# Encoder layer: where the LRU half products stand among the attention steps

## What was changed

Before, a step ran two quarters or none: two at qt 1 and 2 of each unit (head 0: long unit only), and two in each of the last two steps. After, one quarter goes into each of four steps and none into the fifth, from step 5 on for 90 steps; the fifth step holds ScalarE's copy of the half. So 18 halves instead of 16 are done during attention: tile 8 goes from `WHOLE` to `HALF`, its sum goes through DRAM as those of tiles 0 to 7 do, and tiles 9, 10 and 11 stay whole, at places 3, 6 and 8 of the output stage. The last copy and two of the stores' places move accordingly.

```diff
-        SEQ = [0, 1, 2, 8, 9, 3, 10, 4, 11, 5, 6, 7]
-        WHOLE = [SEQ.index(t) for t in range(8, NT)]
+        SEQ = [0, 1, 2, 9, 3, 4, 10, 5, 11, 6, 7, 8]
+        WHOLE = [SEQ.index(t) for t in range(9, NT)]
...
-        SECOND = {"h_in0": ("hp_in0", 16 * 4),
+        SECOND = {"h_in0": ("hp_in0", 16 * 5),
...
+        FIRST_FILL, HALF_STEPS = 5, 5
+
         def fill_count(n):
 
-            blk, head, u, qt = STEPS[n]
-            if n >= NSTEP - 2:
-                return 2
-            if head == 0:
-                return 2 if u and qt in (1, 2) else 0
-            return 2 if qt in (1, 2) else 0
+            return int(n >= FIRST_FILL and (n - FIRST_FILL) % HALF_STEPS < LC and n < FIRST_FILL + HALF_STEPS * IN_STEPS)
...
         def half_out_at(n):
 
-            blk, head, u, qt = STEPS[n]
-            return u and qt == 5 if head == 0 else qt == (5 if u else 3)
+            return FIRST_FILL <= n < FIRST_FILL + HALF_STEPS * IN_STEPS and (n - FIRST_FILL) % HALF_STEPS == LC
...
-        IN_STEPS = 16
+        IN_STEPS = 18
...
             load_x_again(0)
-            store_hp(IN_STEPS - 3)
             store_o(0, HEADS // 2 - 1)
...
             load_x_again(1)
-            load_mf(10)
...
-            half_out(IN_STEPS - 1)
```

## The program it belongs to

```python
def run_trunk(x, p, ...):
    u = rms_norm(h, g_norm[l])
    z = jnp.einsum('bsd,dc->bsc', u, w_in[l])
    ...
    o_att = diff_attention(q, k, v, q_norm[l], k_norm[l], lam, sub_norm[l], lam_init, rel_bias)
    o_lru = rg_lru_branch(xr, conv_w[l], conv_b[l], w_a[l], b_a[l], w_x[l], b_x[l], lru_lambda[l])
    mix = jnp.concatenate([o_att * jax.nn.silu(g_att), o_lru * jax.nn.silu(g_lru)], axis=-1)
    h = h + jnp.einsum('bsc,cd->bsd', mix, w_out[l])
    e = jnp.einsum('bsp,pd->bsd', p[l], w_ple[l]) * jax.nn.sigmoid(
        jnp.einsum('bsd,de->bse', h, w_pg[l]))
    h = h + rms_norm(e, g_ple[l])
```

## Where the time went without the edit

| | before |
|---|---|
| time, median of 3 | 1018.02 us (1017.96 to 1018.74) |
| the profiled execution: time, span | 1017.48 us, 1015.7 us |
| busy: TensorE, VectorE, ScalarE, GpSimd | 986.6, 676.8, 637.7, 483.8 us |
| granted TensorE clock | 0.998 of full speed |
| 500 to 700 us (attention), busy: TensorE, VectorE, ScalarE | 191.5, 193.7, 189.9 us |
| 508 to 738 us: TensorE waits on VectorE for a score bank | 9.3 us, 18 times |
| 508 to 738 us: VectorE waits on TensorE for scores | 2.7 us, 10 times |

### Its profile

The page is one execution under the profiler, slowest core; times in us unless marked ns, Lnnn a source line. Parts: engine busy times, 40 slices in busy tenths (PEclk is TensorE's granted clock), DMA queues, the critical chain, the costliest instruction groups (busy, mean ns, idle before and its releaser), DMA issues.

```text
span 1015.7 us, 15666 instructions
## 1 busy us (share of the span) xinstructions
PE 986.6 (97%) x5714; PEld 781.4 (77%) x5714; DVE 676.8 (67%) x1122; ACT 637.7 (63%) x1051; POOL 483.8 (48%) x396
## 2 busy tenths in 40 slices
PE   8999999999999999999999999999998999999996
PEld 7867777777788888878777777777777888888885
DVE  5745958493583350479999999999958664444444
ACT  6748485845642131569999999999947553444442
POOL 1163243626557550155677677666641116554451
PEclk9999999999999999999999999999999999999999
DMA  9751543323255536849878478353258672122222
GB/s 341 274 153 37 176 150 104 120 83 134 63 168 166 168 101 181 242 127 220 222 205 201 106 200 208 84 156 126 60 178 306 211 260 94 56 80 91 76 76 80
DMA packets 107308, 154.55 MB, mean 152 GB/s; under 512 B 10328, under 2 KB 69592, under 8 KB 107096
## 3 DMA queue, kind: packets, MB, share of 16 engines
q1 hardware_dynamic: 107088, 153.55, 50.2%
q10 hardware_dynamic: 144, 0.00, 0.0%
HBM read 104.17 MB, written 46.20 MB: 148 GB/s over the span
## 4 chain that ended last, share of the span: by engine, by line
PE 73%; DVE 15%; issue 7%; DMA 2%; ACT 2%; SPq 1%; POOL 0%; DVEq 0%; ACTq 0%; POOLq 0%
DVE E_ L1925 10%; PE b_ps L2234 6%; PE b_ps L2372 6%; PE b_ps L2374 6%; PE b_ps L2373 6%; PE b_ps L2236 6%; PE b_ps L2235 6%; PE o_ps L2429 3%; PE s_ps L2385 3%; PE w_ps L2346 3%; PE uT_ps L2309 2%; PE left_ps L2563 2%; PE left_ps L2560 2%; PE left_ps L2562 2%; DVE ratio L1934 2%
## 5 line engine op out<-in xcount | busy, mean ns | idle before, releaser
L1925 DVE CUSTOM_DVE_ANT_0 E_<-s_ps,bias 128x1024 f32<-128x1024 f32 (+1 forms) x184 | 188.2, 1057 | 10.0 <-PE s_ps L2385 9.8
L1398 ACT ACTIVATE E_<-E_,nmax 128x1024 f32<-128x1024 f32 (+1 forms) x184 | 186.5, 1018 | 13.2 <-DVE nmax L1925 13.2
L1097 POOL TENSOR_TENSOR E_<-E_,ratio 128x576 f32<-128x576 f32 (+3 forms) x92 | 84.7, 920 | 92.6 <-DVE E_ L1941 92.6
L1100 POOL TENSOR_TENSOR E_<-E_ 128x576 f32<-128x576 f32 (+3 forms) x92 | 103.7, 1127 | 7.2
L2236 PE MATMUL b_ps<-u_hi,wA_lo 128*128 128x512 f32 x256 | 99.8, 390 | 0.0
L2385 PE MATMUL s_ps<-KL,QL 128*128 128x512 f32 x256 | 88.6, 430 | 8.2 <-DVE nmax L1925 8.0
L1413 ACT ACTIVATE WT<-w_ps 128x1024 f32<-128x1024 f32 (+1 forms) x96 | 83.5, 870 | 5.9 <-PE w_ps L2346 5.5
L2234 PE MATMUL b_ps<-u_hi,wA_hi 128*128 128x512 f32 x216 | 85.6, 396 | 0.0
L2346 PE MATMUL w_ps<-ident,E_ 128*128 128x128 f32 x624 | 83.5, 273 | 2.1 <-ACT WT L1413 2.0
L2346 PEld LDWEIGHTS w_ps<-ident,E_ 128*128 128x128 f32 x624 | 72.5, 140 | 15.2 <-issue 6.3
L2235 PE MATMUL b_ps<-u_lo,wA_hi 128*128 128x512 f32 x216 | 84.1, 389 | 0.0
(11 more groups left out here) (347 smaller groups left out, 2585.5 us busy)
## 6 DMA issues: line engine op xcount, KB each, us to landing
QL<-qk_t SPq DMA_DIRECT2D x32, 256.0 KB, 7.2
KL<-qk_t SPq DMA_DIRECT2D x32, 256.0 KB, 8.6
bias<-line_d SPq DMA_DIRECT2D x8, 960.0 KB, 11.7
x_sb<-in_x SPq DMA_DIRECT2D x12, 512.0 KB, 9.2
z_ch<-z_stage SPq DMA_DIRECT2D x24, 256.0 KB, 2.4
qk_t<-qh SPq DMA_DIRECT2D x24, 256.0 KB, 2.3
qk_t<-ql SPq DMA_DIRECT2D x24, 256.0 KB, 2.8
mf<-mix_t SPq DMA_DIRECT2D x24, 256.0 KB, 5.3
```

What stands on the lines that cost most here:

```text
L1100: gp.tensor_tensor(one, one, two, ALU.add).then_inc(w_gp, 1)
L1398: act.activation(e, e, ACT.Exp, bias=nmax[:, n % 5, c:c + 1], scale=-1.0, accum_out=sums[:, n % 5, c:c + 1]).then_inc(e_done, 1)
L1925: dve.tensor_tensor_reduce(weights_at(n)[:, c, 0:n_tok], s_ps[:, c, 0:n_tok], b[:, ::-1], -1.0, 3e38, ALU.add, ALU.min, nmax[:, n % 5, c:c ...
```

## Forecast, written ahead of the run

The prediction took TensorE's fixed program order, with scores behind quarters around head changes, to bound attention, and TensorE the output stage. Terms +17.5, -5.5 and -1.5 us sum to +10.5 us: 1028 us, range 1013 to 1036.

## On the chip

Change in run time: +1.3%.

The changed kernel takes 1031.22 us (median, 1030.49 to 1031.84) beside 1017.99 us for the kernel before: ratio 1.0131, 95% interval 1.0115 to 1.0147. It is slower, as forecast, 3 us above the forecast 1028 us and inside the range.

A forecast was written before the change was run, and what follows sets the result against it.

The forecast's parts named there:

- Attention longer by 17.5 us, from 2.5 us at each of seven passages: Attention, around each change of head: added quarters delay the scores by 2.5 us at each of seven passages, +17.5 us.
- The size of one passage: Six steps around a head change: 4.8 quarters take 3.6 us, less 0.40 idle and 0.12 slack some 3.0; 2.5 taken.
- the strongest rival: Attention: the four-step lead absorbs the quarters, only the output stage's saving counts, 1012 us; faster by over 0.2% had 0.16.
- What the other steps give back: Attention steps relieved of quarters: VectorE sets the pace there, so the relief buys nearly nothing.
- The output stage shorter by 5.5 us: Output stage, TensorE busy 20.00 of 20.00 us: the ninth tile's eight quarters leave it, -5.5 us.
- 1.5 us saved between the last scores and the output stage: Between last scores and output stage: two quarters fewer are run there, -1.5 us.

## Looking back

### Why the prediction was right, and which of its steps missed

**The main cause.** The change is 13 us slower because quarters of the LRU half products (three 128x512 matmuls each), one to a step, now stand in the last five steps of a head and the first step of the next. In these six steps, called a passage here, TensorE had next to no idle time (0.40 us from 507.60 to 519.15 us) and VectorE takes each score tile almost as soon as it is there. With the new placement alone and the tiles as before the kernel took 1036.75 us against 1018.45; with the ninth tile's LRU half moved into attention alone, and no quarter in those steps, 1014.23 us. These two parts nearly add up: +18.3 - 4.2 = +14.1 us, and the change measured +13.2. With only the long unit's pairs of quarters moved into those steps, unsplit and with no matmul more, the kernel took 1034.56 us.

**Attention longer by 17.5 us, from 2.5 us at each of seven passages: right.** The first to last scores of the long unit grew from 304.1 to 321.6 us. The mechanism held too. Where a passage scores the short unit, TensorE worked through scores, turn and values in 2.69 us, VectorE's steps were 2.07 and 2.08 us long (509.46, 511.53, 513.61) as it caught up, and a quarter makes TensorE's step 3.26 us. TensorE's program has the next scores behind the quarter, so the delay reaches VectorE, whose wait for scores grew by 15.2 us. This is the rule of the Trainium skill, "TensorE: Matmul & The Clock Gate", section "Step-by-step: what each phase is for", that only weight loads are pulled ahead and matmuls stay in program order; the traces agree, as the next scores start only behind the quarter's last matmul, 0.80 us after the quarter's start (511.00 - 510.20). The program makes the scores four steps ahead of the step that uses them, but this lead did not help: it is a fixed order, and TensorE can get ahead of VectorE only by the two score tiles that `s_ps` holds. That the lead absorbs the quarters was the strongest rival, with 1012 us, and it fell.

**The size of one passage: right in sum, by luck, from two errors.** The prediction took 4.8 quarters a passage at 0.74 us each, 3.6 us, and took off 1.1 us: 0.5 us of slack that it had read and the rest by feel. The count holds: 33 quarters in seven passages are 4.7. Both other terms were too large. A quarter alone behind the values takes 0.80 us, but the scores behind it are followed 0.23 us after their start and not 0.34 us, so it made its step only 0.57 to 0.70 us longer (3.25 and 3.26 us instead of 2.61, 2.69 and 2.56). For 4.7 quarters that is 2.7 to 3.3 us, of which 2.5 us were measured, so the passage absorbed 0.2 to 0.8 us and not 1.1. Four quarters in the passage shown cost 2.25 us, and only the first of them met the idle 0.40 us. With one pair moved into the middle of each passage attention grew by 9.8 us, 1.4 us a passage, nearly the whole pair of 1.51 us. What the other steps give back was forecast as nearly nothing. No run measured it by itself; eight quarters added to such steps made attention 0.5 us longer.

**The output stage shorter by 5.5 us: right in direction, 0.3 us too large.** It shrank by 5.2 us in the change and by 4.3 us in the kernel that moves the ninth tile without touching the passages. The step took TensorE as busy all the time there. In the first 35 us of the stage it waits for the normalised output of attention, 3.6 us before, 3.8 us in the change and 3.9 us in the kernel with the ninth tile alone, which waits another 0.5 us for the low part of that output (`m_lo`).

**1.5 us saved between the last scores and the output stage: this step missed.** That piece took 16.9 us instead of 16.5. The step counted two quarters fewer behind the last scores and took TensorE for the pacemaker there. The count was wrong: the kernel before runs four quarters behind them, two in each of the last two steps, and the changed kernel three, one in each of the first three steps. And TensorE does not set the pace: in the changed kernel it waits.

```profile
PE t_ps L2489 <- DVE O_n L1987: 1.6, 1, 1.6
```

It waits for the normalisation of the first output tile, a chain over VectorE and GpSimd that begins behind the last weights:

```profile
757.75 0.69 DVE L1982 TENSOR_REDUCE sso<-O_sq 128x8 f32<-128x512 f32 x1
...
760.81 2.83 DVE L1987 TENSOR_TENSOR O_n<-o_in,rso 128x512 f32<-128x512 f32 x1 [2.38 <-POOL rso L1114]
```

From 757.75 to 763.64 us (760.81 + 2.83) this chain takes nothing from TensorE. In the kernel before it ended at 745.51 us (742.66 + 2.85), and TensorE's last quarters ran until it began the turn of that tile at 745.67; they had been filling a wait:

```profile
742.66 2.85 DVE L1994 TENSOR_TENSOR O_n<-o_in,rso 128x512 f32<-128x512 f32 x1 [2.38 <-POOL rso L1120]
...
745.67 0.63 PE L2496 MATMUL t_ps<-ident,O_n 128*128 128x128 f32 x4
```

With the new placement and the tiles as before no quarter is left behind the last scores, and the turn of that tile still starts 14.30 us after them (749.29 to 763.59), beside 14.35 us in the kernel before (731.32 to 745.67). In the change the quarters stand ahead of the chain: with one in front of it, the next turn of weights starts 3.34 us after the last scores (748.97 to 752.31) and not 2.54 us (731.32 to 733.86), and the chain ends 0.48 us later. This miss of 1.9 us and the 0.3 us of the output stage make up most of the distance between the forecast sum (+10.5 us) and the measured 13.2 us.

**What busy shares would have said.** TensorE's busy share from 500 to 700 us fell from 95.8% to 94.2% while it held up the others more; the Trainium skill, "Perfetto Trace Analysis", section "Identifying the Most-Contended Engine", calls this share not a good measure of how close TensorE is to its limit, as pipelined matmuls look smaller in a trace. No run here tests that; here the share did not tell which engine held up the other. The average slack of a head (about 1.7 us idle of 38.3 before) did not tell which steps could take a quarter.

### What to carry to other kernels

Put filler work by the step and not by the average: list for each step of the period what each engine has to do, and fill only those in which the filling engine is the one that waits. Where two engines are tied by a short queue, as here by two score tiles, slack in one step is of little use in another: evenly spread filler cost 18 us, and the same kind of work in steps with room cost attention 0.5 us for a saving of 4.3 us in the output stage. Look also for filler that already covers a wait: here taking it out gave nothing.

### What the runs showed of the hardware that was not expected

The first 512-column matmul behind the values or the turn takes longer than the next ones; the kernel does the turns and values in fp32, the scores and quarters in fp32r. It takes 0.33 us to the next start (510.20 to 510.53) against 0.23 us for the ones after it. So a single quarter there takes 0.80 us and a pair 1.51 us. But the longer start falls on whichever comes first: scores behind the values are followed after 0.34 us (512.90 to 513.24 in the kernel before), scores behind a quarter after 0.23 us (511.00 to 511.23). Splitting pairs therefore adds little, and the run with unsplit pairs in the passages shows that it isn't the cause of the loss.

A longer wait was followed by a lower clock. With the new placement and the tiles as before, TensorE waited 2.70 us until 763.59 us; its granted clock fell from 1.00 to 0.50 (from 2.4 to 1.2 GHz) between 764 and 765 us and was back at 1.00 from 769 us on. In the changed kernel TensorE waited 1.56 us at the same place, until 763.79 us, and the clock stayed at 1.00.

The long step of the chain at the end of attention is a VectorE product of 2.83 us (760.81), while a GpSimd sum of 2.35 us runs beside it (760.75); the same product for the next tile, at 769.99 us, takes 0.69 us. Whether GpSimd is the reason was not tested.
